# Causal attention heads: the copies of turned blocks moved ahead of the next exponentials, the end mean moved a quarter later, its normalization moved into the next head's first block

## The diff under test

No operation is added or taken away; four are reordered.

- TensorE: `finish(h)` of heads 0 to 2 comes two quarters after `values(h, 3)`, where it came one after.
- ScalarE: `turn(h, 1)` (the copy of the second turned block) comes ahead of the exponentials of block 2. The root of the end norm comes behind the evacuation of the next unit. In head 3 the copies of blocks 0 and 1 come ahead of the exponentials of blocks 1 and 2, and ahead of the gate and the evacuation there.
- VectorE: `mean(h)` comes behind the rotation of the next head. `finish(h)` (Newton step and multiplication, four operations on 128x512) comes behind block 0 of the next head and ahead of block 1; for head 3 it comes behind blocks 0 and 1.

```diff
@@ TensorE, heads 0 to 2
             values(h, 3)
-            quarters(us, 9, 10)
+            quarters(us, 9, 11)
             finish(h)
-            quarters(us, 10, 12)
+            quarters(us, 11, 12)
             values_in(l, h + 1)
@@ ScalarE, heads 0 to 2
             scores(h, 1)
             turn(h, 0)
             square(l, h + 1, 0)
+            turn(h, 1)
             scores(h, 2)
             evac(u0, m.raw[1])
             square(l, h + 1, 1)
-            turn(h, 1)
             scores(h, 3)
...
             output(h)
-            rstd(q.t0[:, :], q.t1[:, :], "att", l, h)
             a.wait_ge(*dve.at("unit", l, h + 1, 0))
             evac(u2, m.raw[0] if h < 2 else m.raw[3])
+            rstd(q.t0[:, :], q.t1[:, :], "att", l, h)
             values_in(h + 1)
@@ ScalarE, head 3
         scores(3, 0)
+        turn(3, 0)
         a.wait_ge(*dve.at("qk", l, 3, 1))
         gate(0)
         scores(3, 1)
-        turn(3, 0)
+        turn(3, 1)
         evac(u0, m.raw[0])
         scores(3, 2)
-        turn(3, 1)
         gate(1)
@@ VectorE
         for h in range(3):
             scores(h, 0)
+            if h:
+                finish(h - 1)
             scores(h, 1)
             if h:
                 scaled(4 * h - 4)
...
-            mean(h)
             rope(l, h + 1, 0)
             rope(l, h + 1, 1)
-            finish(h)
+            mean(h)
         scores(3, 0)
+        scores(3, 1)
+        finish(2)
         gate(0)
-        scores(3, 1)
         scores(3, 2)
```

## The program it belongs to

```python
s = jnp.einsum("bqhcd,bkhcd->bhcqk", q_blk, k) * scale        # c = 0, 1
p = jax.nn.softmax(jnp.where(mask, s, -jnp.inf), axis=-1)
w = p[:, :, 0] - lam * p[:, :, 1]
o = jnp.einsum("bhqk,bkhe->bqhe", w, v)
...
o = rmsnorm(o, subln_w) * (1.0 - lambda_init)                 # per head of 128 columns
return o.reshape(b, S, ATT_WIDTH) * jax.nn.silu(z)
```

## Baseline

| what | before |
|---|---|
| median of 3 runs | 3229.8 us (3229.74 to 3233.24) |
| profiled execution, its own time | 3234.71 us |
| its span | 3233.4 us |
| TensorE busy | 3041.8 us, 94% |
| VectorE busy | 1767.9 us, 55% |
| ScalarE busy | 996.2 us, 31% |
| GpSimd busy | 1953.6 us, 60% |
| heads of layer 0, 506 to 692 us: PE busy / granted clock | 176.11 of 186 us / 0.96 |
| heads of layer 1, 1345 to 1530 us: PE busy / granted clock | 172.35 of 185 us / 0.98 |

### One profiled run, no edit

The page is one execution under the profiler, slowest core; times in us unless marked ns, Lnnn a source line. Parts: engine busy times, 40 slices in busy tenths (PEclk is TensorE's granted clock), DMA queues, the critical chain, the costliest instruction groups (busy, mean ns, idle before and its releaser), DMA issues.

```text
span 3233.4 us, 39573 instructions
## 1 busy us (share of the span) xinstructions
PE 3041.8 (94%) x15184; PEld 2376.0 (73%) x15184; DVE 1767.9 (55%) x2401; ACT 996.2 (31%) x1710; POOL 1953.6 (60%) x1860
## 2 busy tenths in 40 slices
PE   8999999989999989999899999999899999799997
PEld 5787777668778877677787677776677777588686
DVE  6754877751284559676317533334677788600512
ACT  5334213330124331233103232223444444411422
POOL 5566666547676656655567655556466667376363
PEclk9999999999999999999999999999899999999998
DMA  5233222233223322222432222222122221232122
GB/s 201 92 103 106 79 85 85 79 109 130 91 105 107 109 74 103 72 80 80 148 126 93 80 81 69 81 81 70 53 79 72 73 79 66 80 136 101 56 94 89
DMA packets 60876, 298.67 MB, mean 92 GB/s; under 512 B 6512, under 2 KB 7408, under 8 KB 31248
## 3 DMA queue, kind: packets, MB, share of 16 engines
q1 hardware_dynamic: 38496, 251.67, 22.4%
q10 hardware_dynamic: 22192, 44.48, 4.1%
HBM read 274.04 MB, written 16.84 MB: 90 GB/s over the span
## 4 chain that ended last, share of the span: by engine, by line
PE 65%; DVE 24%; ACT 6%; issue 2%; POOL 1%; ACTq 1%; DMA 0%; DVEq 0%; SPq 0%; POOLq 0%
PE bank L420 55%; DVE bank L2043 6%; DVE h_lo L1782 1%; DVE rec_ex L2379 1%; PE bank L748 1%; DVE norm_y L1821 1%; PE bank L765 1%; PE bank L757 1%; DVE rec_cum L2351 1%; DVE newton L1761 1%; DVE rec_lk L2392 1%; DVE rec_lq L2390 1%; PE bank L635 1%; POOL w_lo L2545 1%; DVE newton L1759 1%
## 5 line engine op out<-in xcount | busy, mean ns | idle before, releaser
L420 PE MATMUL bank<-h_hi,w_lo 128*128 128x512 f32 x3712 | 1512.7, 408 | 60.8 <-POOL w_lo L2545 20.6
L420 PE MATMUL bank<-h_hi,w_hi 128*128 128x512 f32 x3712 | 1464.4, 395 | 0.0
L420 PE MATMUL bank<-h_lo,w_hi 128*128 128x512 f32 x3712 | 1463.2, 394 | 0.0
L2543 POOL TENSOR_SCALAR w_hi<-w_raw 128x512 fp32r<-128x512 f32 x928 | 687.7, 741 | 1164.7 <-PE bank L420 1114.5
L2545 POOL TENSOR_TENSOR w_lo<-w_raw,w_hi 128x512 fp32r<-128x512 f32 x928 | 1288.5, 1388 | 77.4
L420 PEld LDWEIGHTS bank<-h_hi,w_lo 128*128 128x128 f32 x3712 | 707.3, 191 | 279.0 <-issue 48.2
L420 PEld LDWEIGHTS bank<-h_hi,w_hi 128*128 128x128 f32 x3712 | 707.0, 190 | 153.8
L420 PEld LDWEIGHTS bank<-h_lo,w_hi 128*128 128x128 f32 x3712 | 708.9, 191 | 147.4 <-issue 9.1
L1005 ACT ACTIVATE raw<-bank 128x512 f32<-128x512 f32 x148 | 88.5, 598 | 423.4 <-PE bank L420 366.7
L2043 DVE SCALAR_TENSOR_TENSOR bank<-cfm_up,par,bank 128x512 f32<-128x512 f32 x232 | 175.4, 756 | 8.3
L1768 DVE TENSOR_TENSOR sumsq<-sumsq,bank 128x512 f32<-128x512 f32 x80 | 55.0, 687 | 184.4 <-ACT bank L1681 150.1
(11 more groups left out here) (360 smaller groups left out, 2762.8 us busy)
## 6 DMA issues: line engine op xcount, KB each, us to landing
w_raw<-in_wall SPq DMA_DIRECT2D x230, 1024.0 KB, 4.9
x_scratch<-xT ACTq DMA_DIRECT2D x12, 1024.0 KB, 5.1
xT<-x_scratch ACTq DMA_DIRECT2D x12, 1024.0 KB, 7.1
ssd_abc<-acs_scratch ACTq DMA_DIRECT2D x16, 512.0 KB, 3.7
first_xin<-in_x SPq DMA_DIRECT2D x4, 1024.0 KB, 11.7
out<-last_z SPq DMA_DIRECT2D x4, 1024.0 KB, 4.2
w_raw<-in_wall SPq DMA_DIRECT2D x8, 256.0 KB, 10.9
att_tq<-att_uq ACTq DMA_DIRECT2D x32, 64.0 KB
```

Of the source, the lines that this page charges most:

```text
L420: mm = t.matmul(bank[BANK[u]][:, :], w[:, CS16[k]], h[:, k, :], start=(k == 0 and w is m.w_lo[b]), stop=(k == KT - 1 and w is m.w_hi[b] an ...
L2543: g.tensor_scalar(m.w_hi[b][:, part], m.w_raw[b][:, part], 1.0, 1.0, ALU.mult, ALU.mult).then_inc(*s.hi.inc(u, n))
```

## Expected

TensorE was taken to set the time, busy 176 of 186 us in the first layer's heads, so only its waits could be won. The terms -17 - 3 + 15 + 8 + 4 gave +7 us: 3237 us, range 3225 to 3247.

## Timing with the edit

Run time stayed within half a per cent, up by 0.23%.

| what | before | after |
|---|---|---|
| median of 10 runs | 3231.0 us | 3238.5 us (3232.97 to 3243.45) |
| ratio to before | | 1.0023, 95% interval 1.0013 to 1.0033 |
| span of the profiled execution | 3233.4 us | 3236.1 us |
| layer 0, head 1: first scores to head 2's first scores | 48.52 us | 50.74 us |
| layer 0, head 2: the same to head 3 | 47.58 us | 50.95 us |

What follows compares the result with a forecast made beforehand.

Steps and rivals of the forecast that it cites:

- A new wait of 3.7 us at the first product with v: Heads 1 and 2 of both layers: block 0's copy comes late behind block 1's exponentials; about 3.7 us each, +15 us.
- A low clock behind each: Behind each new wait at the first product with v, the lower granted clock costs an estimated 2 us; +8 us.
- All 17 us of old waits: TensorE's waits for turned-block copies in heads 1 to 3 and ahead of sums of squares all go; -17 us.
- 3 us of clock come back behind the old waits: Where the granted clock is 0.76 behind the old waits, some 3 us more come back; -3 us.
- The norm and gate ahead of block 2 return 2 us of head 3's gain per layer: Head 3: norm and gate push back the exponentials of blocks 2 and 3, about 2 us per layer; +4 us.

## Review

### Why the prediction was right, and where it was off

The forecast was 7 us slower, and the kernel became 7.5 us slower (3238.5 against 3231.0 us). The main cause is VectorE's end norm of the previous head, put between the masks of blocks 0 and 1 in heads 1 and 2. With only that move made in the kernel before, it took 3246.9 us against 3232.4, a ratio of 1.0040 (1.0025 to 1.0055). With the norm put behind block 1 in the kernel after, it took 3231.7 us, the time of before. That the total came within 0.5 us is partly luck: the measured difference is known to within about 3.5 us, and terms that were missed or mis-sized (below) offset each other.

- **A new wait of 3.7 us at the first product with v, in heads 1 and 2 of both layers, 15 us: right.** The four waits are 3.74, 3.74, 3.74 and 3.75 us. They run as foreseen: norm, mask of block 1, its exponentials, copy of block 0, product with v. The size agrees in part by luck: the norm was put at 3.2 us and took 4.0, beside GpSimd's splits, while small operations of blocks 0 and 1 around it took 1.1 us less than before.
- **A low clock behind each, 2 us, 8 us in all: right in kind, a little small.** The granted clock was 0.64 for 8 us behind the first (0.57 to 0.79 behind the four), and the stretch from that product to the second turn grew from 4.1 us to 6.7, 6.9, 5.7 and 6.4 us, 9.3 us in all.
- **All 17 us of old waits (ahead of the second product with v, of head 3's first, and of the sums of squares) go: this step was wrong in part.** They did go from their places. But a wait of 0.75 us came up at the last product with v in heads 0 to 2 of both layers, 4.5 us in all. ScalarE now waits for block 1's turn before it starts block 2's exponentials, and the chain from there through VectorE's norm of the next head's q and k to the last copy was just in time before: the copy ended 0.05 us ahead of the product. With block 1's copy put back the kernel took 3234.3 us, and two of the six waits were left. Where no 3.7 us wait stood ahead of it, this wait was 2.05 to 2.15 us in heads 1 and 2 (norm behind block 1, or left out, or ahead of block 0), some 8.4 us over both layers, so about half of the 17 us could not be had with any of these orders.
- **3 us of clock come back behind the old waits: undersized.** The stretches behind the old waits in layer 0's head 1 and in head 3 of both layers became 1.7 us shorter each, 5.0 us in all.
- **The norm and gate ahead of block 2 return 2 us of head 3's gain per layer: about right.** A wait of 1.4 us came up at its third product with v. The head still became 2.5 us shorter per layer, since its first wait of 2.3 us and the low clock behind it are gone.

Put together from these sizes, the sum is -17.0 - 5.0 + 15.0 + 9.3 + 4.5 + 2.9 = +9.7 us. By the lengths of the heads in the two profiled executions it is 6.5 us (11.9 in heads 1 and 2, less 4.9 in head 3 and 0.4 in head 0). Most of the difference is that a wait which goes away gives back more than its row says: where a wait of 0.79 us ahead of a sum of squares fell away, the stretch from the last product with v to the next head's scores became 1.04 us shorter.

My expectations for two tests of the cause missed. I expected 3222 us with the norm behind block 1 and 3220 us with it back ahead of block 0, and got 3231.7 and 3230.2 us. The delay is not tied to one place. The chain of VectorE and ScalarE from the first mask of a head to its last copy has no slack: with the copy of block 0 brought forward the 3.7 us waits vanished and the time stayed at 3239.3 us, spread over three later waits. Left out of the computation, the two norms per layer freed 25 us (3213.8 us), so each costs about 6 us where the change put it and 4.1 to 4.5 us in the two other places tried with the rest of the change (3230.2 and 3231.7 less 3213.8 us, over four norms). Those are offset there by what the change saves in head 3 and by the old waits that it removed, which is why both kernels land on the time of before.

What stays open: whether an order exists in which the norm costs nothing. None of the runs had one, and none moved the four other multiplications (3.1 us) that stand in VectorE's chain between blocks 1 and 2. How much the norm costs in the place it had before the change, with nothing else changed, was not measured either.

### What to carry to other kernels

Before moving work of a helper engine between two steps of a block, look at what the step behind it releases: 4.0 us of VectorE work put ahead of a mask reached TensorE, the bottleneck, as a wait of 3.7 us, by way of ScalarE, and cost a low clock on top. When moving it away from one place only brings up waits at the next ones, the engine's chain through the stage is the limit and reordering trades places; leaving the work out once shows what it is worth in all. And check whether a wait that a reordering removes would not have gone by itself: here the 1.8 us waits also vanished with no copy moved, in a kernel where TensorE came 3.4 us later.

### What the runs showed of the hardware

- The same four VectorE operations on 128x512 (the norm) took 0.69, 0.69, 0.69 and 0.75 us while GpSimd was idle (with the norm behind block 1), and 0.69, 0.98, 1.66 and 0.90 us while GpSimd split weights (with the norm back ahead of block 0). GpSimd's own operation was longer there too, 1.06 instead of 0.62 us. The Trainium skill (page "SBUF — State Buffer", section "SBUF: two separate sides") says that VectorE and GpSimd share one pair of ports, which the one that starts first holds for its whole instruction, for VectorE operations with two SBUF inputs among others, against a GpSimd operation that reads SBUF. The trace agrees: 0.62 against 1.06 us and 0.69 against 1.66 us.
- The granted clock did not fall by the length of a wait alone. Behind four waits of 3.74 us the following stretch grew by 2.6, 2.8, 1.6 and 2.3 us, and of the two waits of 1.8 us in layer 0 of the kernel before one was followed by a clock of 0.76 and the other by 1.00. The granted clock has two levels, 1.2 and 2.4 GHz, and a share between 0.5 and 1.0 is a mean over a stretch with both. The Trainium skill (page "TensorE: Matmul & The Clock Gate", section "What's actually happening") says that the clock is set by how busy TensorE has been recently. The trace agrees in kind: 1.00 in the stretches without a wait, 0.57 to 0.79 behind the four waits of 3.74 us.
